# A long two-model kernel: group norm made inside the second scan, z tiles last, no last state, two norms from one pass

## The edit

There are four parts. (1) Both norms come from one pass over the squares of h: since the second norm follows the first, its root is that of the sum of squares weighted by g*g + eps, with eps*eps as the bias. TensorE sums with weights for the second norm behind each turned tile, GpSimd adds the plain squares for the first, and h itself is scaled by VectorE after the convolution of the first lru tile. The 16 meta columns are normed earlier. Roots are taken as exp(-0.5 ln x). (2) The pairs of in2 come in the order 2, 8 to 23, 3 to 7, so that the z tiles, which need no convolution, are last. (3) The group sums are made with a full matrix of ones, so that every partition has them; ScalarE makes the inverse roots of four groups at a time within the scan, and VectorE scales the finished chunks of a group in each of the last 8 steps. After the scan only the last one or two chunks are scaled, in two halves, with the differences of each half behind them. (4) In the last chunk no new state is made. out2 starts with its first block products, with the last two group sums between them.

```diff
+IN2_PAIRS = [2, *range(8, 24), *range(3, 8)]
+GROUP_SCALED = {32: 4, 33: 5, 34: 0, 35: 1, 36: 2, 37: 3, 38: 6, 39: 7}
...
 # TensorE, the two norms
+            for n in range(6):
+                pe.matmul(ps[:, 6, :], ones, con[:, 0:512], start=True, stop=True)
             pe.wait_ge(sem("moe_ready"), CHUNKS)
...
+                    for c in range(CHUNKS):
+                        m = pe.transpose(ps[:, k % 2, c * P:(c + 1) * P], moe[:, c, k * P:(k + 1) * P], ident)
+                    m.then_inc(sem("moe_turned"), 1)
                 if k >= 2:
...
+                    pe.matmul(ps[:, 7, :], gain_sq[:, j:j + 1].broadcast_to([P, P]), moe_sq[:, j, :], start=(j == 0),
+                              stop=(j == DT - 1)).then_inc(sem("squares_used"), 1)
...
-            norm_sums(2, False)
-            norm_sums(3, True)
...
 # TensorE, the scan
-                if n >= 2:
+                if n < 2:
+                    pe.wait_ge(sem("seven_added"), 3 * (SEVEN["in2"] + len(IN2_PAIRS) - 1) + 2 + n)
+                else:
...
+                if c < len(CH5) - 1:
+                    m = pe.matmul(ps[:, 4 + n % 2, 256:512], b_tok[0:cnt, n % 3, :], xdd[0:cnt, n % 2].rearrange("p h n -> p (h n)"),
+                                  start=True, stop=True)
...
                 for e in range(2):
-                    m = pe.matmul(ps[0:SSD_G, bank, col:col + cnt], ccol("pick", SSD_G - 1 - g, SSD_G),
-                                  gsq[n % 2][:, e, 0:cnt], start=(g == 0 and e == 0), stop=(g == SSD_G - 1 and e == 1))
+                    m = pe.matmul(gsum(g, cnt), ones, gsq[n % 2][:, e, 0:cnt], start=(e == 0), stop=(e == 1))
...
-            pe.wait_ge(sem("group_inverse"), 1)
-            pe.wait_ge(sem("ssd_out_read"), len(SSD))
-            for g in range(SSD_G):
...
-                for s in range(2):
-                    m = pe.matmul(ps[:, 4 + 2 * (g % 2) + s, 0:HALF], ident[0:SSD_G, g:g + 1].broadcast_to([SSD_G, P]),
-                                  groot[:, s * HALF:(s + 1) * HALF], start=True, stop=True)
-                m.then_inc(sem("b4_done"), 1)
-            out_product("out2", [xbc[:, k, :] for k in range(SSD_X)], ("mix2_ready", SSD_X), 8)
+            last = len(SSD) - 1
+            group_sums(last - 2)
+            out_product("out2", [xbc[:, k, :] for k in range(SSD_X)], ("mix2_ready", SSD_G), 8,
+                        {1: lambda: group_sums(last - 1), 3: lambda: group_sums(last)})
...
 # ScalarE
-            norm_squares(2, lambda k: h[:, k, META:T2], lambda k: ("moe_added", k + 1), 0, SEQ)
-            norm_root(2, SEQ)
...
+                act.activation(moe_sq[:, k, :], h[:, k, META:T2], ACT.Square).then_inc(sem("squares_ready"), 1)
+            act.wait_ge(sem("squares_used"), SQ0[3] + DT)
+            act.activation(rs[:, META:T2], ps[:, 7, :], ACT.Ln, bias=eps2, scale=1.0 / D)
+            act.drain()
+            act.activation(rs[:, META:T2], rs[:, META:T2], ACT.Exp, scale=-0.5).then_inc(sem("root_ready"), 1)
...
+            def group_root(c, half):
+                act.wait_ge(sem("group_sums"), SSD_G * c + 4 * half + 4)
+                lo, cnt = CH5[c]
+                r = group_r[:, 2 * half:2 * half + 2, :, lo:lo + cnt]
+                act.activation(r, ps[:, 6 + half, 0:4 * gcols].rearrange("p (x b n) -> p x b n", x=2, b=2)[:, :, :, 0:cnt], ACT.Ln,
+                               bias=eps, scale=1.0 / (2 * P))
+                act.drain()
+                act.activation(r, r, ACT.Exp, scale=-0.5).then_inc(sem("group_inverse"), 1)
...
+                if n >= 9 and (n - 9) % 4 == 0:
+                    group_root((n - 9) // 8, (n - 9) // 4 % 2)
+            group_root(len(CH5) - 1, 1)
...
 # VectorE
+            for k in range(DT):
+                stt(u[:, k, META:T2], h[:, k, META:T2], gain_in[:, k:k + 1], rs[:, META:T2], mul, mul).then_inc(sem("normed"), 1)
...
+                if i == 0:
+                    for k in range(DT):
+                        stt(h[:, k, META:T2], h[:, k, META:T2], pcol("normf_g", k), moe_root, mul, mul).then_inc(sem("normed"), 1)
+                    dve.drain().then_inc(sem("norm_applied"), 2)
...
+            def group_scaled(g, first, last):
...
+                lo, hi = CH5[first][0], sum(CH5[last])
+                dve.wait_ge(sem("group_inverse"), 2 * last + g // 4 + 1)
+                for e in range(2):
+                    x = xbc[:, 2 * g + e, lo:hi]
+                    m = stt(x, x, pcol("gate_norm", 2 * g + e), group_r[:, g // 2, g % 2, lo:hi], mul, mul)
+                return m
...
+                if n in GROUP_SCALED:
+                    g = GROUP_SCALED[n]
+                    group_scaled(g, 0, nc5 - 2 if g < 4 else nc5 - 3).then_inc(sem("mix2_ready"), 1)
+            for k in range(0, OK, OK // 2):
+                for g in (k // 2, k // 2 + 1):
+                    group_scaled(g, nc5 - 1, nc5 - 1)
+                for g in (4 + k // 2, 5 + k // 2):
+                    group_scaled(g, nc5 - 2, nc5 - 1)
+                dve.drain()
+                m = differences(t_out2[:, :, k:k + OK // 2, :], xbc[:, k:k + OK // 2, :], xbc[:, OK + k:OK + k + OK // 2, :],
+                                FROM["out2"])
+                m.then_inc(sem("terms_ready" if k else "mix2_ready"), 1)
...
 # GpSimd: the plain sum of squares of the first norm
+                    m = pool.tensor_tensor(moe_sum, moe_sq[:, 0, :] if k == 1 else moe_sum, moe_sq[:, k, :], ALU.add)
```

More of the change, by code:

```diff
@@ L401, in program @@
         gsq = [sq[:, n, 0:2 * P].rearrange("p (e n) -> p e n", e=2) for n in range(2)]
-        gsum = [(6 + c % 2, P * (c // 2)) for c in range(len(CH5))]
-        groot = rs[0:SSD_G, :]
+        gcols = CH5[0][1]
+        gsum = lambda g, cnt: ps[:, 6 + g // 4, gcols * (g % 4):gcols * (g % 4) + cnt]
+        group_r = z2[:, :, :].rearrange("p (x a b) n -> p x a b n", x=4, a=2)[:, :, 1]
         block = ctx.enter_context(nc.Block())
@@ L414, in load_unit @@
                     sp.wait_ge(sem(name), count)
-                m = IN0_LOADED[n - U0["in0"]] if U0["in0"] <= n < U0["out0"] else n
+                m = n
+                if U0["in0"] <= n < U0["out0"]:
+                    m = IN0_LOADED[n - U0["in0"]]
+                if U0["in2"] <= n < U0["out2"]:
+                    m = IN2_LOADED[n - U0["in2"]]
                 sp.dma_start(ring[:, slot, :], a["stream"][m]).then_inc(sem(f"unit_loaded{slot}"), 16)
@@ L427, in stream_rest @@
                 trips = max(units, 0) // WSLOTS
-                if trips > 1 and stage not in ("in1", "in0"):
+                if trips > 1 and stage not in ("in1", "in0", "in2"):
                     per = ENDED[n0][1] - ENDED[n0 - WSLOTS][1]
@@ L932, in _, with moe_sums @@
                     gate_up(s + 1)
-            pe.wait_ge(sem("moe_ready"), CHUNKS)
-            for k in range(DT):
-                if k >= 2:
[L937 to L940, removed]
-            norm_sums(2, False)
-            norm_sums(3, True)
+            pe.wait_ge(sem("dn_read"), len(MSTEPS))
+            pe.wait_ge(sem("squares_ready"), SQ0[2] + DT)
+            for k in range(DT):
+                m = pe.matmul(ps[:, 4, 0:META], ones, meta_sq[:, k, :], start=(k == 0), stop=(k == DT - 1))
+            m.then_inc(sem("squares_used"), DT)
+            pe.wait_ge(sem("result_loaded0"), 32)
+            for n in range(6):
+                pe.matmul(ps[:, 6, :], ones, con[:, 0:512], start=True, stop=True)
+            pe.wait_ge(sem("moe_ready"), CHUNKS)
+            for k in range(DT + 2):
+                if k < DT:
+                    if k >= 2:
+                        pe.wait_ge(sem("moe_added"), k - 1)
+                    for c in range(CHUNKS):
+                        m = pe.transpose(ps[:, k % 2, c * P:(c + 1) * P], moe[:, c, k * P:(k + 1) * P], ident)
+                    m.then_inc(sem("moe_turned"), 1)
+                if k >= 2:
+                    j = k - 2
+                    pe.wait_ge(sem("squares_ready"), SQ0[3] + j + 1)
+                    pe.matmul(ps[:, 7, :], gain_sq[:, j:j + 1].broadcast_to([P, P]), moe_sq[:, j, :], start=(j == 0),
+                              stop=(j == DT - 1)).then_inc(sem("squares_used"), 1)
+            def moe_sums():
+                pe.wait_ge(sem("squares_ready"), SQ0[3] + DT + 1)
+                pe.matmul(ps[:, 6, :], ones, moe_sum, start=True, stop=True).then_inc(sem("squares_used"), 1)
             q0, n0 = Q0["in0"], U0["in0"]
@@ L966, in _ @@
                 in0(2 * i)
+                if i == 0:
+                    moe_sums()
                 in0(2 * i + 1)
@@ L1093, in block_product, with seven @@
                 return m
-            def seven(g, a, s, b, t, n, terms, third=0, second=0, banks=0):
+            def seven(g, a, s, b, t, n, terms, third=0, second=0, banks=0, between=None, ahead=None, begun=False):
                 if g >= 2:
                     pe.wait_ge(sem("seven_added"), 3 * (g - 2) + 3)
```

(92 more changed lines are left out.)

68 lines of the change are left out of this document (43 added, 25 removed).

## What the kernel has to compute

```python
# end of first_block                     # start of second_block, per layer
h = h + gt2[:, None, :] * moe            h = concatenate([meta, x], axis=1)
return rmsnorm(h, normf_g)               h = h + rms_norm(mixer(rms_norm(h, pre), ...), post)

# mamba2_mixer, second layer of second_block
z, xbc, dt = split(u @ w_in)
xbc = silu(causal_dwconv(xbc, conv_w, conv_b))
y = ssd_chunked(xs, dt, a, bs, cs)       # per chunk: a product inside the chunk, one with the
y = y + d_skip[:, None] * xs             # state before it, and the state for the next chunk
y = y * silu(z)
yg = y.reshape(bsz, L, 8, 256)
yg = yg * rsqrt(mean(yg * yg, axis=-1) + 1e-6)
y = yg.reshape(bsz, L, 2048) * gate_norm
return y @ w_out
```

## Where the time went without the edit

| what | us |
|---|---|
| median of 3 runs (lowest, highest) | 2813.1 (2812.12, 2819.36) |
| the profiled execution, its time | 2812.33 |
| the profiled execution, its span | 2810.5 |
| TensorE busy | 2599.0 (92%) |
| VectorE busy | 1358.3 (48%) |
| ScalarE busy | 652.1 (23%) |
| GpSimd busy | 701.3 (25%) |

### Its profile

One profiled execution on the slowest core, in us unless ns is written; L12 is line 12 of the kernel. 1 busy time (PEld: TensorE's weight loads), 2 busy tenths in 40 slices (PEclk: granted clock), 3 DMA queues, 4 the chain that ended last, 5 costly groups with the idle time before them and its releaser, 6 DMA issues.

```text
span 2810.5 us, 36674 instructions
## 1 busy us (share of the span) xinstructions
PE 2599.0 (92%) x13975; PEld 1938.7 (69%) x13975; DVE 1358.3 (48%) x2604; ACT 652.1 (23%) x1455; POOL 701.3 (25%) x658
## 2 busy tenths in 40 slices
PE   6999887789995899999899999999998999999998
PEld 3554683533332687768788888788886687888887
DVE  5565643411113444562656862414657834557832
ACT  2212221111111365531211110222226601111100
POOL 1521220021220000031143431034335630244420
PEclk9999998799998999999999999999999989999999
DMA  6232003389883121011122222222220011222222
GB/s 265 106 135 118 34 1 135 143 329 417 359 331 131 43 75 64 31 46 67 69 90 76 91 90 120 75 90 86 80 90 2 2 60 60 81 84 91 76 120 90
DMA packets 49643, 312.83 MB, mean 111 GB/s; under 512 B 12224, under 2 KB 14528, under 8 KB 18368
## 3 DMA queue, kind: packets, MB, share of 16 engines
q1 hardware_dynamic: 39520, 290.30, 26.8%
q0 software_dynamic: 9216, 17.85, 1.7%
q10 hardware_dynamic: 736, 2.37, 0.2%
HBM read 351.10 MB, written 16.78 MB: 131 GB/s over the span
## 4 chain that ended last, share of the span: by engine, by line
PE 62%; DVE 3%; ACT 1%; DVEq 1%; issue 1%; POOL 0%; ACTq 0%; POOLq 0%
PE ps L1091 33%; PE ps L543 5%; PE ps L1151 5%; PE ps L1131 5%; PE ps L1220 2%; PE ps L1063 2%; PE ps L1128 1%; PE ps L1085 1%; DVE work L1927 1%; PE ps L1034 1%; PE ps L1357 1%; PE ps L1329 1%; PE ps L1020 1%; PE ps L1352 1%; PE ps L1365 1%; DVE u L1927 1%
## 5 line engine op out<-in xcount | busy, mean ns | idle before, releaser
L543 PE MATMUL ps<-u,ring 128*128 128x264 f32 (+2 forms) x928 | 283.7, 465 | 7.9 <-DVE u L1927 5.2
L1091 PE MATMUL ps<-work,ring 128*128 128x264 f32 (+2 forms) x1172 | 275.3, 389 | 2.8 <-DVE work L1927 1.5
L1927 DVE SCALAR_TENSOR_TENSOR work<-tmp,par,work 128x528 f32<-128x528 f32 (+1 forms) x332 | 265.6, 800 | 24.7
L1924 DVE TENSOR_TENSOR work<-work 128x128 f32<-128x128 f32 (+8 forms) x461 | 238.3, 552 | 77.7 <-ACT work L1817 22.4
L1091 PEld LDWEIGHTS ps<-work,ring 128*128 128x128 f32 x1172 | 225.7, 193 | 41.4 <-issue 2.3
L543 PEld LDWEIGHTS ps<-u,ring 128*128 128x128 f32 x928 | 176.7, 192 | 105.5 <-issue 81.5
L1091 PE MATMUL ps<-work 128*128 128x264 f32 (+2 forms) x1012 | 238.0, 383 | 0.0
L1091 PE MATMUL ps<-u,ring 128*128 128x264 f32 (+1 forms) x992 | 229.3, 385 | 0.0
L1091 PEld LDWEIGHTS ps<-work 128*128 128x128 f32 x1012 | 192.6, 190 | 29.4
L1091 PEld LDWEIGHTS ps<-u,ring 128*128 128x128 f32 x992 | 188.5, 190 | 30.4 <-issue 0.4
L2892 POOL TENSOR_TENSOR work<-ring 128x512 f32<-128x512 f32 (+1 forms) x46 | 68.2, 1483 | 478.3 <-PE ps L1091 351.6
(11 more groups left out here) (439 smaller groups left out, 4355.8 us busy)
## 6 DMA issues: line engine op xcount, KB each, us to landing
ring<-in_stream SPq DMA_DIRECT2D x169, 1024.0 KB, 4.9
work<-in_experts SPq DMA_DIRECT2D x25, 2048.0 KB, 14.2
work<-in_experts SPq DMA_DIRECT2D x25, 1024.0 KB, 16.2
ring<-in_experts SPq DMA_DIRECT2D x7, 2048.0 KB, 14.1
ring<-in_experts SPq DMA_DIRECT2D x7, 1024.0 KB, 16.1
work<-rows_out SPq DMA_DIRECT2D x4, 1024.0 KB, 7.9
h<-in_x_fm SPq DMA_DIRECT2D x1, 2048.0 KB, 10.3
rows_in<-work ACTq DMA_DIRECT2D x4, 512.0 KB, 2.6
```

The costliest lines, as they stand in the source:

```text
L543: m = pe.matmul(ps[:, 2 * (q % 2) + half, at0:at0 + cnt], ring[:, (n + b // 16) % WSLOTS, b % 16 * P:(b % 16 + 1) * P], x[:, lo:lo + cnt], ...
L1091: m = pe.matmul(ps[:, bank, 0:n], w[kk], x[kk], start=fresh and kk == 0, stop=ends and kk == len(w) - 1, skip_group_check=not fresh)
L1924: return dve.tensor_tensor(out, x, y, op)
L1927: return dve.scalar_tensor_tensor(out=out, in0=x, scalar=s, in1=y, op0=op0, op1=op1)
```

## Forecast, written ahead of the run

TensorE was taken to bound nearly all of the kernel, including the scan, but to wait around the scan and in the two norms; 2813 - 20 - 7 - 20 + 3 = 2769 us, range 2758 to 2784.

## On the chip

The edit saved 1.0% of the run time.

The changed kernel takes 2787.5 us (median of 4 runs, 2778.0 to 2788.5), the kernel before 2812.6 us (4 runs, 2808.1 to 2819.4). The ratio is 0.990 with a 95% interval of 0.988 to 0.993: it is faster by 25 us. The forecast of 2769 us was not reached, and the time lies above its range of 2758 to 2784 us. The profiled execution of the changed kernel took 2787.08 us, its span is 2785.3 us.

What follows compares the result with a forecast made beforehand.

Steps and rivals of the forecast that it cites:

- small scalings: After the last gate, about 2237: with root and half the differences, twice, under 10 us of block products needing only finished chunks.
- the scaling of u at the norms: Closing the norms' chain after one square, one column sum and two activations, about 4 us together, before in0 starts.
- what the dropped state saves: In the scan: TensorE saves 0.64 us in 8 steps, but VectorE gets two scalings in each, so nothing is gained.
- The norms: From the last addition of h to in0: in0 starts near 919 instead of 939.1, a gain of 20 us.
- The start of the scan: Between the end of in2 and the scan: with z tiles last, 7 us less of convolutions and silu.
- Within the scan: Steps of 2.9 us with TensorE full: nothing gained from the dropped state, and perhaps 3 us of cost.
- wide sums and roots on ScalarE: In the scan: wider weights of the group sums and nine root pairs on ScalarE may cost 3 us.
- Behind the scan: From the last state product to out2's third block: complete near 2254 instead of 2272, 3 us of next pair done, gain 20.
- The forecast time of 2254: Behind the scan: when out2's third block should be complete, instead of 2272.
- The strongest way to the other side: ScalarE roots and wide sums add over 1.2 us to all 40 steps; scan gives 50 us back, time 2819 us.

## Afterwards

### Why the prediction was right or wrong

The kernel became faster as forecast, by 25 us in place of 44. The gain comes from three places at which TensorE waited or ran sums and broadcasts for a norm alone: 16.1 us at the two norms, 7.9 us ahead of the second scan and 11.8 us behind it. The step of the prediction that failed is the price of VectorE's new scalings: it took the "small scalings" behind the scan and the scaling of u at the norms as short, and let the two in each of the last eight steps use up no more than the dropped state saves. The main cause of the miss is that VectorE and GpSimd hold each other up when both work on SBUF, which the sum had at no price. With the three pieces of GpSimd work left out that run beside VectorE's new scalings (its sum of squares in the norms, its two products in the scan's last chunk, its weight sums for the first pair of out2), the kernel took 2770.6 us, 17 us less than the changed one.

That these 2770.6 us are close to the forecast 2769 is partly chance. In the trace of that kernel the four parts gave 20.4, 7.9, 0.3 and 17.4 us, 46 in all where 44 were forecast, and the rest of the kernel took 7 us more than before the change, 3.9 of them before the turning began.

- The norms, forecast -20, measured -16.1. The start of in0 came as forecast: the chain of one square, one sum, two activations and one scaling put it at 919.7, forecast 919. What failed is that this start was taken for the whole gain. The first tile of in0 needs all eight scalings of u; alone they take 0.7 us each, but the first ones came about 1.6 us apart, as GpSimd's sum of squares was still running. With that sum left out the eight took 5.4 us instead of 8.2 and the stretch gave 20.2 us.
- The start of the scan, forecast -7, measured -7.9. With the z tiles first again the wait grew from 5.0 to 12.5 us, so this part is shown alone.
- Within the scan, forecast +3, measured +5.7, and for another reason, so that the sign is right by luck. The forecast put the cost on wide sums and roots on ScalarE; but from the first masked decay to that of step 32, a stretch with six pairs of root activations, it is 90.4 us after and 90.5 before. The loss lies in the last eight steps, most of which take 3.6 us where they took 2.9. That VectorE would use up what the dropped state saves was forecast; that two of its scalings of 424 columns take 2.06 us instead of 1.23 was not. With GpSimd's products of that chunk left out a step took 2.8 us and the eight steps 5.4 us less: without the collision the scan would have come out level.
- Behind the scan, forecast -20, measured -11.8. The forecast named 2230.6 as the end of the last state product; that is the end of the third from last, the last product with the state ends at 2234.4 and the last product for a new state at 2235.0. The forecast time of 2254 does not rest on this, as it was counted from the last gate at 2237: it had the third block product complete 20 us after the last product with the state. It was complete after 28.8. Of these 9 us, 4.6 are GpSimd's four weight sums, which the change lets start at once after the last gate, in the very time of VectorE's eight short scalings: 9.40 us beside them, 2.52 without. Some 2 us are TensorE's clock: after a wait for the differences it was granted half of its full clock, and eight matmul records took 3.8 us where they take 1.7 at the full one; this is read from the trace and not tested by a run. The rest, some 2.5 us, lies in terms that the sum did not price one by one: a half of the differences took 5.0 us, and the second root was there only 6.0 us after the last product with the state, its last group sum queued behind block products on TensorE.
- The rest of the kernel was forecast unchanged and lost 4.9 us: 1.0 before the turning, 1.6 at the start of the first layer's out product, 1.5 around the down product, and 0.9 at the end. The 1.5 us around the down product come and go between runs of kernels that are alike there (the stretch took 173.2 to 174.9 us). At the first out product two VectorE instructions of 272 columns took 4.54 us beside GpSimd's weight sums; in the kernel before the same two took 0.63 us, while GpSimd was idle. The code is unchanged there, but how the two engines meet has shifted. That this is the cause of the 1.6 us was only read, not tested.
- The strongest way to the other side, over 1.2 us more on every one of the 40 steps, did not happen: the first 32 steps kept their pace.

### What to carry to other kernels

When work moves off a critical chain onto GpSimd, or an operand of VectorE moves from PSUM to SBUF, price the scalings at the pace they have beside a GpSimd at work, not at their pace alone: here 1.2 us each in place of 0.3 for short ones, and 1.0 in place of 0.6 for 424 columns. Look in the new order for what GpSimd starts at the very moment when VectorE holds the chain; one early start of its additions took back 4.6 us of what the change had freed. And let a producer make the tiles with the longest work behind them first: 7.4 us for nothing but another order.

### What the runs showed of the hardware

- Eight VectorE scalings with two SBUF operands (104 to 210 columns each) took 9.40 us beside four GpSimd additions of 1024 columns and 2.52 us without them; GpSimd's additions became little longer (2.43 to 2.48 us in place of 2.35). With one of the two operands in PSUM, scalings of 528 columns took 0.72 us beside the same additions and 0.72 us without.
- The delay goes both ways: GpSimd's gate product of 208 columns took 0.98 us beside VectorE's scalings and 0.62 us alone. Beside long VectorE instructions GpSimd loses more. At the first out product of the kernel before, VectorE's differences of 1584 columns ran back to back, and GpSimd's additions of 1024 columns took 3.7 to 4.0 us in place of 2.35:

```profile
1226.76 4.00 POOL L2896 TENSOR_TENSOR work<-work,ring 128x1024 f32<-128x1024 f32 x1 [5.39 <-issue]
```

- VectorE instructions with a single tensor operand, in SBUF, took longer beside GpSimd, too: two of 272 columns took 0.63 us in the kernel before, with GpSimd idle, and 4.54 us in the kernel after, beside two of its additions. No run took these additions away, so the cause is read from the lines.

```profile
1224.48 0.63 DVE L1921 TENSOR_SCALAR work<-work 128x272 f32<-128x272 f32 x2
```

```profile
1209.39 4.54 DVE L1995 TENSOR_SCALAR work<-work 128x272 f32<-128x272 f32 x2
```

- TensorE's clock fell in waits of about 4 us behind the scan: granted 0.50, which is 1.2 GHz, in the stretch of 2237.2 to 2239.7, after 4.3 us of idling, and still in that of 2245.1 to 2248.9, after 3.9 us more. From 2252.8 on it was 1.00.
- One run of a kernel had a granted clock of 0.55 from about 810 us to its end, and took 4618 us; the same kernel took 2781 us in the next run. TensorE was busy for 97% of it, so idling of TensorE does not explain it, and the time of such a run compares with nothing.
